# The moment at which the kept residual rows are read back in a mixture-of-experts layer

**Profile.** The page is one execution under the profiler, slowest core; times in us unless marked ns, Lnnn a source line. Parts: engine busy times, 40 slices in busy tenths (PEclk is TensorE's granted clock), DMA queues, the critical chain, the costliest instruction groups (busy, mean ns, idle before and its releaser), DMA issues.

```text
span 652.7 us, 9020 instructions
## 1 busy us (share of the span) xinstructions
PE 595.6 (91%) x3679; PEld 424.8 (65%) x3679; DVE 323.7 (50%) x650; ACT 154.0 (24%) x298; POOL 154.7 (24%) x125
## 2 busy tenths in 40 slices
PE   3799999999999999999999798999999878887875
PEld 3569999988888876744788696555555434444421
DVE  1443117816070326736977864455456655254347
ACT  5234532113223213346221111101101000100123
POOL 0041642333432300013620111222212211111200
PEclk9989999999999999999999889999999998899999
DMA  7985640753303059987961989999999999999984
GB/s 268 386 320 194 219 162 1 264 193 124 113 17 130 0 176 372 382 296 273 340 215 75 390 316 381 416 419 417 420 418 415 421 419 414 422 419 416 402 346 175
DMA packets 53452, 188.42 MB, mean 289 GB/s; under 512 B 6000, under 2 KB 6184, under 8 KB 42272
## 3 DMA queue, kind: packets, MB, share of 16 engines
q1 hardware_dynamic: 45176, 166.33, 65.5%
q0 software_dynamic: 7264, 18.86, 7.7%
q10 hardware_dynamic: 968, 2.63, 1.1%
HBM read 172.28 MB, written 21.79 MB: 297 GB/s over the span
## 4 chain that ended last, share of the span: by engine, by line
PE 72%; DMA 16%; DVE 6%; SPq 2%; ACT 2%; issue 1%; DVEq 0%; POOLq 0%; ACTq 0%
DMA ring<-in_w_up_e 12%; PE bank L1227 12%; PE bank L1228 11%; PE bank L1229 11%; PE bank L1581 10%; PE bank L1601 5%; PE bank L1443 3%; PE bank L1186 3%; SPq L564 2%; PE bank L1203 2%; PE bank L1526 2%; PE bank L1573 2%; DMA arena_cd<-expert_in_rows,idx 1%; PE bank L1463 1%; PE bank L1281 1%; PE bank L1706 1%
## 5 line engine op out<-in xcount | busy, mean ns | idle before, releaser
L1581 PE MATMUL bank<-ring,arena_ab 128*64 128x256 f32 x336 | 78.1, 386 | 12.4 <-DMA ring<-in_w_up_e 12.0
L753 POOL TENSOR_TENSOR w_lo<-ring,w_hi 128x1024 fp32r<-128x1024 f32 x25 | 61.3, 2453 | 109.8 <-ACT w_hi L940 109.8
L1585 PE MATMUL bank<-ring,arena_ab 128*64 128x256 f32 x336 | 78.1, 386 | 0.0
L1581 PEld LDWEIGHTS bank<-ring,arena_ab 128*64 128x64 f32 x336 | 45.9, 139 | 45.7 <-DMA ring<-in_w_up_e 18.0
L1751 DVE TENSOR_TENSOR arena_ab<-arena_ab,bank 64x256 f32<-64x256 f32 x32 | 19.4, 607 | 104.8 <-ACT arena_ab L1123 104.7
L1227 PE MATMUL bank<-arena_ab_r,w_hi 128*128 128x320 f32 x192 | 61.6, 321 | 3.7 <-DVE xn_lo L1751 3.6
L1227 PE MATMUL bank<-w_hi,arena_ab_r 128*128 128x512 f32 x160 | 63.3, 396 | 0.0
L1228 PE MATMUL bank<-w_lo,arena_ab_r 128*128 128x512 f32 x160 | 62.9, 393 | 0.0
L1229 PE MATMUL bank<-w_hi,xn_lo 128*128 128x512 f32 x160 | 62.8, 392 | 0.0
L861 POOL DMA_INDIRECT expert_out_rows<-arena_ab,row_out x31 | 31.5, 1016 | 129.7 <-DVE arena_ab L1751 123.9
L1228 PE MATMUL bank<-xn_lo,w_hi 128*128 128x320 f32 x192 | 59.4, 310 | 0.0
(11 more groups left out here) (319 smaller groups left out, 1111.6 us busy)
## 6 DMA issues: line engine op xcount, KB each, us to landing
ring<-in_w_ada SPq DMA_DIRECT2D x11, 2048.0 KB, 12.6
ring<-in_w_down_e SPq DMA_DIRECT2D x21, 1024.0 KB, 23.9
ring<-in_w_gate_e SPq DMA_DIRECT2D x21, 1024.0 KB, 21.0
ring<-in_w_up_e SPq DMA_DIRECT2D x21, 1024.0 KB, 23.9
ring<-in_w_in SPq DMA_DIRECT2D x6, 2048.0 KB, 8.4
arena_ab<-in_w_down_e SPq DMA_DIRECT2D x15, 512.0 KB, 24.8
expert_out_rows<-ring SPq DMA_DIRECT2D x1, 5120.0 KB, 21.8
x<-in_w_gate_e SPq DMA_DIRECT2D x5, 1024.0 KB, 25.9
```

The costliest lines, as they stand in the source:

```text
L753: pool.tensor_tensor(as_piece(w_lo[p_ % 2], p_), piece_of(w, p_), as_piece(w_hi[p_ % 2], p_), ALU.subtract).then_inc(w_lo_ready, 1)
L1581: pe.matmul(bank[2 + p_][0:BLK, 0:DE], lhs, w_gate(s)[:, kt, :], start=(kt == 0), stop=(kt == KT - 1))
L1585: last = pe.matmul(bank[2 + p_][BLK:2 * BLK, 0:DE], lhs, up_rows(s, kt), start=(kt == 0), stop=(kt == KT - 1))
```

**Starting point.**

| what | value |
|---|---|
| median of 3 runs | 655.53 us (654.91 to 659.09) |
| profiled execution, its own time | 655.16 us |
| profiled execution, span | 652.7 us |
| PE busy | 595.6 us (91%) |
| DVE busy | 323.7 us (50%) |
| ACT busy | 154.0 us (24%) |
| POOL busy | 154.7 us (24%) |
| DMA moved | 188.42 MB, mean 289 GB/s |
| chain that ended last, by engine | PE 72%, DMA 16%, DVE 6%, SPq 2%, ACT 2% |

**Reference program.**

```python
x = x + g1 * m                                     # after the mixer: these rows are kept
xn = rmsnorm(x, norm_ffn_g) * (1 + sc2) + sh2
...
def expert_step(acc, inp):
    w1e, w3e, w2e, ge = inp
    hid = jax.nn.silu(t @ w1e) * (t @ w3e)
    return acc + ge[:, None] * (hid @ w2e), None
...
x = x + g2 * hier_moe(xn, ...)                     # the kept rows come back here
y = rmsnorm(x, final_norm_g)
```

**Modification.** SyncE waits for the evacuation of expert 30's results before it issues the two reads of the residual rows. The rest of its program, and all other engines, stay as they were.

```diff
             sp.wait_ge(gu_mm, EXPERTS - 2)
             kept_rows = x1_rows.rearrange("(t p) n -> p t n", p=P)
+            sp.wait_ge(y_ev, EXPERTS - 1)
             sp.dma_start(x[:, 0:4, :], kept_rows[:, 0:4, :]).then_inc(x1_back, 16)
             sp.wait_ge(down_mm, EXPERTS - 2)
             sp.dma_start(x[:, 4, :], kept_rows[:, 4, :]).then_inc(x1_back, 16)
```

**Estimate beforehand.** The prediction took transfers to bound the kernel where the change acts. After a start-up loss partly taken up and result reads slipping 0 to 2 us, it summed 655.5 + 0.9 = 656.4 us, range 653.6 to 659.4.

**Outcome.** The edit hardly moved the run time (+0.49%).

| | kernel before | after the change |
|---|---|---|
| median | 656.77 us (653.25 to 659.18, 21 runs) | 659.91 us (655.0 to 662.46, 21 runs) |
| ratio | | 1.0049, 95% interval 1.0031 to 1.0067 |
| profiled execution, its own time | 655.16 us | 660.66 us |
| profiled execution, span | 652.7 us | 658.5 us |
| PE busy | 595.6 us | 601.7 us |

What follows compares the result with a forecast made beforehand.

Steps and rivals of the forecast that it cites:

- the base of 655.5: Time of the whole kernel before the change, 655.5 us, to which the forecast added 0.9 us.
- a start-up of 1 to 2 us: Residual reads issued late: the queue stands partly idle for an estimated 1 to 2 us while a transfer starts.
- Weights are not delayed, and the reads come to a nearly empty queue: DMA queue: the early reads stood behind expert weights without delaying them; asked for at 614.5 us, they meet little.
- Part of the loss is taken up by the slack behind: Transfers from 618 to 622 us run at only 250 GB/s, so part of the start-up loss is absorbed there.
- The scatter stays at 7.1 us within 1 us: Expert 30's scatter shares engines with the residual rows in both kernels, so its 7.1 us stays, within 1 us either way.
- The residual rows land near the time of before, for sums with some slack: Residual rows land at about 623 to 626 us, against 624.8 before; TensorE's sums needing them have some slack.
- The end follows the first result read one to one: Final sums and norms run behind the first result read's landing, so the end follows it nearly one to one.
- The one with the whole 6.3 us in front of the results: Residual transfer overlaps nothing and goes wholly ahead of the result reads: 661.8 us; slower by over 1% had chance 0.09.
- The one in which a freer scatter lands 2 to 3 us earlier: Scatter runs freer of a filled queue and lands 2 to 3 us earlier: 653 us; faster by over 1% had 0.03.

**Why the prediction was wrong.**

**Main cause.** The change issues the 2 MB read of residual rows late, and that alone costs the time. The early read had helped to keep the DMA queue full while the last experts computed. Held back to the moment when expert 30's results are evacuated (E in what follows), it leaves the queue partly dry around E (336, 156 and 273 GB/s in three stretches where 417, 414 and 406 went before), 1.16 MB or 2.8 us of transfer, and its bytes then flow beside expert 30's scatter and ahead of the result reads. The scatter took 8.2 us instead of 7.1, and the residual rows were complete 11.1 us behind E instead of 10.4. That the late 2 MB are the cause is shown by three runs: with only the 0.5 MB read held back the ratio to the kernel before was 1.000 (0.998 to 1.003); with both reads held to the expert before, 2.6 us earlier, 0.998 (0.995 to 1.001); with the wait of the change but tiles 2 and 3 not read back, so half of the 2 MB, 0.998 (0.995 to 1.000). By which path the late bytes reach the end of the kernel is shown only in part.

**The forecast** was 656.4 us, 0.9 us over the base of 655.5, with a range to 659.4 and 0.88 on a change within 1%. Measured were 659.91 us and +0.49% (0.31 to 0.67): within 1%, but over three times the forecast size, and outside the range. The base came 1.2 us higher over 21 runs than over the 3 that the forecast went by; with the new base the time would have been inside, but the change of 3.2 us (2.0 to 4.4) would still not have been the forecast 0.9. The step that failed is the cost of the late issue: a start-up of 1 to 2 us, partly taken up, with the scatter's own time left as it was and one us at the end for each us at the results.

**Weights are not delayed, and the reads come to a nearly empty queue.** The first was right: from 5 us ahead of E to 10 behind it the work of the engines is the same, and the last weight transfer in the chain took 24.9 us with the early read behind it and without. That the queue is nearly empty at E was right too (156 GB/s in the two microseconds ahead of it). What failed is the price put on this, 1 to 2 us for the start-up behind the issue. The queue was dry already ahead of the issue: the window from 610 to 615 us, at 414 GB/s before, had been kept full in part by the residual rows, and without them it fell to 336 GB/s from five to two microseconds ahead of E and to 156 in the last two. With the start-up behind E (273 GB/s where 406 went) the loss measured 2.8 us. The Trainium skill, in DMA: Bandwidth & Descriptors, section Rules for kernel authors, says to issue a transfer early and wait for it late, so that its fixed cost overlaps; the trace agrees, and shows that here it is the idle time ahead of the issue that counts as well.

**Part of the loss is taken up by the slack behind.** Right, and it can be sized, as an estimate: from 3 to 8 us behind E the kernel before moved 363 and 183 GB/s where 414 would go, so 1.9 us were to spare before the scatter had landed. With both reads held to the expert before, the hole was 1.8 us and cost nothing measurable. Of the 2.8 us of the change 0.9 are then left, the very figure of the forecast; that is luck, as the larger loss met a larger slack, and the end came 3.2 us later and not 0.9.

**The scatter stays at 7.1 us within 1 us.** Missed: 8.2 us in the changed kernel, 8.6 and 9.3 in two variants of it (TensorE's wait moved behind the sums that do not need these rows, and the gap ahead of that wait filled with matmuls), 7.0 to 7.1 where the 2 MB were asked for earlier. The Trainium skill, in DMA: Bandwidth & Descriptors, section Issuing engines are not separate DMA queues, says that transfers of all issuing engines run on the same 16 DMA engines and interleave. The traces agree: with 2 MB in flight beside it the scatter landed near the end of that flow (404 GB/s until 8 us behind E, landing at 9), and with 1 MB it took 7.7 us. With both reads held to the expert before, it was expert 29's scatter that started beside the 2 MB: it took 8.5 us, against 6.4 in the kernel before, but was not the last to land.

**The residual rows land near the time of before, for sums with some slack.** 11.1 us behind E against 10.4 in the profiled pair, but 12.5 and 13.4 in the same two variants: later than the 8.5 to 11.5 us that the forecast allowed. The slack was thin: in the kernel before TensorE already idled 1.8 us for these rows, and ahead of its sums of result tile 0 it idled only 0.77 us more for VectorE (timeline):

```profile
631.43 1.99 PE L1706 MATMUL bank<-ring,kept 128*128 128x512 f32 x4 [0.77 <-DVE ring L1751]
```

In the changed kernel the rows came 0.8 us later and the twelve matmul records behind them took 1.7 us longer at the lower clock; together this is 2.5 us, so those sums started 1.6 us late.

**The end follows the first result read one to one.** Not in the profiled pair, where the first result sum starts 14.4 us behind E in both, and the chain of the changed kernel runs through the residual rows and TensorE's sums. In the variant that moved TensorE's wait behind the sums that do not need these rows, the first result sum started at 16.3 us and the chain ran through the scatter and the result reads, but 1.8 us there went with a ratio of 1.0042 (1.0009 to 1.0076), 2.8 us at the end and about that of the change. The late flow delays both the rows and the results, and taking the one wait away left the other.

**The rivals.** The one with the whole 6.3 us in front of the results (661.8 us) was closer in kind than the sum: the late flow does stand ahead of the results, though only a part of it adds to the time. The one in which a freer scatter lands 2 to 3 us earlier (653 us) went the wrong way: it landed 1.1 us later.

**What stays open.** How the 3.2 us (2.0 to 4.4) come about behind E. The first result sum was not late in the profiled pair, and 1.8 us late in the two variants of the change that filled the gap on TensorE or moved its wait; the sums of result tile 0 started 18.6 to 19.2 us behind E in these three traces, and 16.6 to 18.1 in the kernel before and the three that lost nothing. That the tail adds to a delay was measured once: matmuls that put those sums off by 1.8 us, with no transfer moved, cost 3.5 us (2.0 to 5.0). TensorE's clock may have a share. It is not a sign of the change, as the kernel with only the small read held back showed the same low clock in its trace and lost nothing by its median; and with the clock kept at 1.0 behind the wait for the rows, by matmuls that fill the gap, the loss stayed at 0.52% (0.30 to 0.73), though in some executions that fill may have cost time itself. An estimate from the runs: among 35 of the kernel before, 0.01 less of mean granted clock goes with about 2.9 us more, and the changed kernel's mean was 0.974 against 0.976 to 0.977, so the clock would go with 0.5 to 1 us of the loss, whether as its cause or as a consequence of the waits.

**What to carry to other kernels.**

A transfer that seems to do nothing but stand in a queue may be what keeps the queue full; before holding it back, ask of a window at full rate whose bytes these are, and when the queue runs dry without them. To estimate what a hole in a full queue delays, take its length less the idle stretch that follows before the next dependent transfer, and sum both in bytes; what the rest then costs at the end has to be measured. And one trace of each kernel can put a whole loss on a thing that varies from run to run; if the same symptom stands in a variant that loses nothing, it is not enough as a cause.

**What the runs showed of the hardware.**

TensorE's granted clock is not set by the program alone: its mean over one execution ran from 0.968 to 0.986 in 35 runs of the kernel before. In the last 30 us the traces differ too: 1.0 behind the residual rows in one trace of the kernel before, 0.51 to 0.64 in that of the change, 1.0 with its gap filled, 0.50 in a variant that was as fast as the kernel before.

A scatter that starts beside a large read lands later: 7.0 to 7.1 us for expert 30's when the 2 MB had been asked for earlier, 7.7 beside 1 MB, 8.2 to 9.3 beside 2 MB, one trace each.

An f32 matmul of 512 columns with 128 rows leaves two records, and five of them took 4.56 us, 0.91 us each at the full clock.
